# Modulation, tap building, second projections and the last tile rearranged in a streaming-encoder block

### What is the reference?

```python
def reference(x, c, ...):                       # x (1, 16384, 1024) f32, one layer
    mod = silu(c) @ w_ada + b_ada               # shift1, scale1, gate1, shift2, scale2, gate2
    h = LN(x) * (1 + scale1) + shift1
    z = h @ w_in + b_in                         # 1024 -> 7 * 1024
    a_val, a_gate, b_gb, b_gc, b_x, g_a, g_b = split(z)
    u = causal_depthwise_conv(a_val * sigmoid(a_gate), conv_a_w) + conv_a_b      # 31 taps
    y_a = silu(LN(u, ln_a_g, ln_a_b)) @ w_a_out + b_a_out
    v = b_gb * causal_depthwise_conv(b_gc * b_x, conv_b_w)                       # 3 taps
    y_b = v @ w_b_out
    out = (sigmoid(g_a) * y_a + sigmoid(g_b) * y_b) @ w_o + b_o
    x = LN(ALPHA * x + (1 + gate1) * out, ln1_g, ln1_b)
    h = LN(x) * (1 + scale2) + shift2
    f = square(relu(h @ w_up + b_up))                                            # 1024 -> 4096
    return LN(ALPHA * x + (1 + gate2) * (f @ w_down + b_down), ln2_g, ln2_b)
```

### What does the change do?

`modulate_tiles` gives the slices 0 to 4 to ACT and 5 to 7 to DVE, and is called in two parts, one group apart: the slices (5, 0, 6, 1, 2), then (7, 3, 4). The statistics and the normalisation of the last two tiles of block 0 (`ln0_part(7, 9)`) are issued two halves earlier. `build_wt(0)` and `build_wt(1)` (tap matrices) move from the end of the GLU to its groups 20 and 22. The second projections inside the up projection start at group 2 and come every 6.5 groups instead of at 4 and every 6; their transposes come 11 groups behind the projection instead of 13. Inside the merge the transposes of tiles 6 and 7 come one group later. The last tile of the last block does its second half of columns in two quarters of 256, each with its own residual and statistics.

```diff
-    def modulate_tiles(hT, r_hT, t0, t1, sc, sh, rm):
-        for kc in range(KC):
+    def modulate_tiles(hT, r_hT, t0, t1, sc, sh, rm, part=None):
+        for kc in (range(KC) if part is None else ((5, 0, 6, 1, 2), (7, 3, 4))[part]):
...
-            if kc < 5:
+            if kc >= 5:
                 dve.op(lambda e: e.tensor_scalar(view, view, ...
...
+        def mod(ip):
+            i, part = divmod(ip, 2)
+            modulate_tiles(h2T, r_h2T, 2 * i, 2 * i + 2, SC2, SH2, r_mod2, part)
...
         P1["trans"](5)
+        ln0_part(7, 9)
         half(2, 0, *w4)
         P1["trans"](6)
         scale(1)
         half(3, 0, *w4)
-        ln0_part(7, 9)
         half(0, 1, *w4)
         P1["trans"](7)
...
+                    if n_ in (20, 22):
+                        build_wt((n_ - 20) // 2)
                     glu_side(n_)
...
-        build_wt(0)
-        build_wt(1)
         if b > 0:
             put_halo(1, p, r_p)
...
         for t in range(NT):
+            if last and t == NT - 1:
+                break
             for q_ in range(4 - nq):
...
         if last:
-            e2(NT - 1, True)
+            t = NT - 1
+            e2(t - 1)
+            e3(t - 1)
...
+            dve.op(lambda e: e.tensor_copy(st3[:, 0, :], sl5[t]["st"][:, 0, :]), ...)
+            for h in range(2):
+                bk, o_ = (t, 0)[h], 512 + h * 256
+                grp = PEGroup(pe, bank_res[bk])
+                for q_ in range(4):
+                    wd, rd = tl[q_][0], tl[q_][1]
+                    for kc in range(KC):
+                        fc = q_ * 8 + kc
+                        grp.mm(bank_ap[bk][:, 0:256], fT[:, fc, t * 128:(t + 1) * 128], wd[:, kc, h * 256:(h + 1) * 256], ...)
+                os_ = slice(o_, o_ + 256)
+                dve.op(lambda e: e.tensor_tensor(gt[h][:, 0:256], bank_ap[bk][:, 0:256], g2b[:, os_], ALU.mult), ...)
+                dve.op(lambda e: e.tensor_tensor(x1[t][:, os_], gt[h][:, 0:256], x1[t][:, os_], ALU.add), ...)
+                dve.op(lambda e: e.bn_stats(st3[:, 1 + h, :], x1[t][:, os_]), ...)
+            dve.op(lambda e: e.bn_aggr(sl["mv"], st3), ...)
+            ln_sqrt(128, sl, eps2_t)
+            ln_recip(128, sl, nmr=False)
+            for h in range(2):
+                hs = slice(h * 512, (h + 1) * 512)
+                ln_affine_dve(x1[t][:, hs], ...)
+                out_events.append(sp.dma(drows(y, b, t)[:, hs], x1[t][:, hs], ...))
...
-            plan.add(min(9 * g + 14, 30), pp["mod"], g)
+            for part in range(2):
+                plan.add(min(9 * g + 14, 30) + part, pp["mod"], 2 * g + part)
...
-        p3_plan(pp, 2, 3, (1, 2, 4, 5, 7), 4)
+        p3_plan(pp, 2, 3, (1, 2, 4, 5, 7), 3, 1)

-    def p3_plan(pp, first, step, lags, mlag):
+    def p3_plan(pp, first, step, lags, mlag, late):
...
-            n = first + step * t
+            n = first + int(step * t)
...
-                plan.add(n + lag, pp[key], t)
+                plan.add(n + lag + (1 if key == "trans" and t >= 6 else 0) * late, pp[key], t)
             if t % 2 == 1 and t < 6:
-                plan.add(n + lags[4] + mlag, pp["mod"], t // 2)
+                for part in range(2):
+                    plan.add(n + lags[4] + mlag + part, pp["mod"], t - 1 + part)
...
-    p3_plan(H2[1], 4, 6, (2, 4, 7, 9, 13), 9)
+    p3_plan(H2[1], 2, 6.5, (2, 4, 7, 9, 11), 12, 0)
```

More of the change, by code:

```diff
@@ L661, in trans, with mod @@
             transpose_evac(xn[i % nxn], npart, r_xn[i % nxn], hT, r_hT[ri], dv, None if raw else (SC1, SH1, r_mod1), n_dve)
-        def mod(g):
-            modulate_tiles(hT, r_hT[1:], 3 * g, min(3 * g + 3, NT), SC1, SH1, r_mod1)
+        def mod(gp):
+            g, part = divmod(gp, 2)
+            modulate_tiles(hT, r_hT[1:], 3 * g, min(3 * g + 3, NT), SC1, SH1, r_mod1, part)
         return dict(hT=hT, r_hT=r_hT, load=load, stats=stats, root=root, norm=norm, trans=trans, mod=mod, n=len(tiles))
@@ L725, in trans @@
             dma_transpose(h2T[:, :, t * 128:(t + 1) * 128], h2n[t % 2], own("tr2_%d" % (t % 2)), [r_h2n[t % 2]], r_h2T[t])
-        def mod(i):
-            modulate_tiles(h2T, r_h2T, 2 * i, 2 * i + 2, SC2, SH2, r_mod2)
+        def mod(ip):
+            i, part = divmod(ip, 2)
+            modulate_tiles(h2T, r_h2T, 2 * i, 2 * i + 2, SC2, SH2, r_mod2, part)
         return dict(h2T=h2T, r_h2T=r_h2T, load=load, bias=bias, proj=proj, root1=root1, ln1=ln1, root2=root2, ln0=ln0, trans=trans, mod=mod, nx1=nx1)
@@ L969, in put_halo, with build_wt @@
                    reads=[r_halo[i]], writes=[x_ for y_ in rt for x_ in y_])
+        wt2, r_wt2 = [], []
+        def build_wt(q):
+            if q < 2:
+                wt2.append(sb(OFF_WT + q * 5120, [128, 4, LAGS, 128], BF16, "wt"))
+                r_wt2.append(newres("wt%d" % q, OFF_WT + q * 5120, 5120))
+            t = wt2[q % 2]
+            tab = wtab[:, q * 20:(q + 1) * 20, :].unsqueeze(2).broadcast_to([128, 20, GC, R])
+            msk = cmask[:, 0:128].rearrange("p (c q) -> p c q", q=R).unsqueeze(1).broadcast_to([128, 20, GC, R])
+            dve.op(lambda e: e.tensor_tensor(t.rearrange("p a m (c q) -> p (a m) c q", q=R), tab, msk, ALU.mult),
+                   reads=[r_wtab, r_cmask], writes=[r_wt2[q % 2]])
         def relay(j, c):
@@ L1020, in token_mix @@
         r_cb = [newres("cb%d" % q, OFF_CB + q * 2048, 2048) for q in range(16)]
-        wt2 = [sb(OFF_WT + i * 5120, [128, 4, LAGS, 128], BF16, "wt") for i in range(2)]
-        r_wt2 = [newres("wt%d" % i, OFF_WT + i * 5120, 5120) for i in range(2)]
         cbf = [sb(OFF_TMP + 6144 + i * 1024, [128, 512], BF16, "cbf") for i in range(4)]
@@ L1037, in flush_stats @@
                 del pend[0:2]
[L1039 to L1044, removed]
         def conv_chunk(q):
@@ L1377, in down @@
         if last:
-            e2(NT - 1, True)
+            t = NT - 1
+            e2(t - 1)
+            e3(t - 1)
+            q4 = sb(OFF_TQ + 3584, [128, 24], F32, "q4")
+            st3 = q4[:, 0:18].rearrange("p (a b) -> p a b", a=3)
+            sl = dict(mv=q4[:, 18:20], sd=q4[:, 20:21], res=newres("q4", OFF_TQ + 3584, 96))
+            rh = [newres("x1h%d" % h, offs[t] + h * 2048, 2048) for h in range(2)]
+            dve.op(lambda e: e.tensor_copy(st3[:, 0, :], sl5[t]["st"][:, 0, :]), reads=[sl5[t]["res"]], writes=[sl["res"]])
+            for h in range(2):
[5 more added lines that the diff above has]
+                        fc = q_ * 8 + kc
+                        grp.mm(bank_ap[bk][:, 0:256], fT[:, fc, t * 128:(t + 1) * 128], wd[:, kc, h * 256:(h + 1) * 256],
+                               [r_fT[fc][t // 4]] + rd, last=(fc == FC - 1))
+                os_ = slice(o_, o_ + 256)
+                dve.op(lambda e: e.tensor_tensor(gt[h][:, 0:256], bank_ap[bk][:, 0:256], g2b[:, os_], ALU.mult),
+                       reads=[bank_res[bk], r_g2], writes=[r_gt[h]])
+                dve.op(lambda e: e.tensor_tensor(x1[t][:, os_], gt[h][:, 0:256], x1[t][:, os_], ALU.add), reads=[r_gt[h], rh[1]], writes=[rh[1]])
+                dve.op(lambda e: e.bn_stats(st3[:, 1 + h, :], x1[t][:, os_]), reads=[rh[1], sl["res"]], writes=[sl["res"]])
+            dve.op(lambda e: e.bn_aggr(sl["mv"], st3), reads=[sl["res"]], writes=[sl["res"]])
+            ln_sqrt(128, sl, eps2_t)
+            ln_recip(128, sl, nmr=False)
+            for h in range(2):
+                hs = slice(h * 512, (h + 1) * 512)
+                ln_affine_dve(x1[t][:, hs], 128, sl, rh[h], bc[:, hs], bc[:, 1024 + h * 512:1536 + h * 512])
+                out_events.append(sp.dma(drows(y, b, t)[:, hs], x1[t][:, hs], own("yh%d" % h), reads=[rh[h]]))
         else:
```

### What did one profiled run look like?

The page is one execution under the profiler, slowest core; times in us unless marked ns, Lnnn a source line. Parts: engine busy times, 40 slices in busy tenths (PEclk is TensorE's granted clock), DMA queues, the critical chain, the costliest instruction groups (busy, mean ns, idle before and its releaser), DMA issues.

```text
span 1152.3 us, 18934 instructions; the slowest of 8 cores (1146.9 to 1152.3 us)
## 1 busy us (share of the span) xinstructions
PE 1092.9 (95%) x6516; PEld 568.6 (49%) x6516; DVE 668.3 (58%) x1136; ACT 412.9 (36%) x708; POOL 176.2 (15%) x159
## 2 busy tenths in 40 slices
PE   1689999999999999999999999989999999999996
PEld 1366776444446667644444444434444444444443
DVE  4538766945643267587787767776122682220576
ACT  2335445842342234584344643335200043430000
POOL 4004011011001010111321021210330000004200
PEclk9999999999999999999999999999999999999999
DMA  9999999979779763497886677756965399755712
GB/s 186 180 139 129 146 144 128 198 160 145 93 99 167 109 118 46 62 182 152 137 152 110 139 138 136 142 99 131 228 89 74 55 177 245 109 74 80 103 63 84
DMA packets 171453, 148.36 MB, mean 129 GB/s; under 512 B 54960, under 2 KB 159808, under 8 KB 171104
## 3 DMA queue, kind: packets, MB, share of 16 engines
q0 software_dynamic: 106736, 87.73, 56.0%
q1 hardware_dynamic: 64624, 59.43, 20.5%
HBM read 203.22 MB, written 16.79 MB: 191 GB/s over the span
## 4 chain that ended last, share of the span: by engine, by line
PE 71%; DVE 12%; ACT 6%; issue 5%; DMA 4%; POOL 1%; DVEq 0%; SPq 0%; ACTq 0%; POOLq 0%
PE bank L161 70%; DMA wb<-w_in 4%; DVE slot L500 3%; ACT nb L1109 2%; DVE cbuf L1101 2%; DVE x L515 1%; DVE x L696 1%; DVE x L517 1%; ACT L1227 1%; DMA bstage<-bc 1%; DVE h2T L603 1%; ACT sg L1227 1%; ACT sg L1181 1%; DVE tb L1240 0%; DVE fT L1282 0%
## 5 line engine op out<-in xcount | busy, mean ns | idle before, releaser
L161 PE MATMUL bank<-hT,wb 128*128 128x512 bf16 (+4 forms) x2112 | 386.4, 336 | 2.5 <-ACT sg L1181 1.7
L161 PEld LDWEIGHTS bank<-hT,wb 128*128 128x128 bf16 x2112 | 203.2, 98 | 158.9 <-issue 12.8
L161 PE MATMUL bank<-h2T,wb 128*128 128x512 bf16 x1024 | 223.5, 379 | 5.1 <-DVE x L696 5.1
L161 PE MATMUL bank<-wb,fT 128*128 128x512 bf16 x960 | 208.7, 379 | 0.0
L161 PEld LDWEIGHTS bank<-h2T,wb 128*128 128x128 bf16 x1024 | 99.8, 98 | 126.3 <-issue 7.1
L161 PEld LDWEIGHTS bank<-wb,fT 128*128 128x128 bf16 x960 | 93.9, 98 | 113.3
L1280 ACT ACTIVATE rr<-bank,pvec 128x512 bf16<-128x512 f32 x128 | 85.1, 683 | 109.5 <-PE bank L161 106.3
L1282 DVE TENSOR_TENSOR fT<-rr 128x512 bf16<-128x512 bf16 x128 | 64.6, 525 | 91.1 <-ACT rr L1280 91.1
L505 ACT ACTIVATE slot<-slot,eps 128x1 f32<-128x1 f32 (+1 forms) x65 | 18.2, 292 | 274.5 <-DVE slot L502 261.0
L1300 DVE TENSOR_TENSOR gt<-bank,g2b 128x512 f32<-128x512 f32 x32 | 21.9, 683 | 119.2 <-PE bank L161 119.2
L138 POOL DMA_DIRECT2D wb<-w_in x40 | 36.7, 948 | 303.5 <-PE bank L161 303.3
(11 more groups left out here) (118 smaller groups left out, 1119.6 us busy)
## 6 DMA issues: line engine op xcount, KB each, us to landing
wb<-w_in POOLq DMA_DIRECT2D x16, 1024.0 KB, 13.4
wb<-w_up POOLq DMA_DIRECT2D x16, 1024.0 KB, 13.9
wb<-w_down POOLq DMA_DIRECT2D x15, 1024.0 KB, 10.8
wada<-w_ada POOLq DMA_DIRECT2D x12, 1024.0 KB, 19.9
wb<-w_in POOLq DMA_DIRECT2D x24, 512.0 KB, 10.8
xt<-xs SPq DMA_DIRECT2D x16, 512.0 KB, 9.1
x<-xs SPq DMA_DIRECT2D x16, 512.0 KB, 5.7
x1d<-x SPq DMA_DIRECT2D x16, 512.0 KB, 4.2
```

Source lines behind the costliest of these rows:

```text
L161: inst = pe.h.matmul(out, lhsT, rhs, start=self.first, stop=last)
```

### How fast was the old version?

| what | value |
|---|---|
| time, median of 3 runs | 1155.52 us (1155.02 to 1156.23) |
| the profiled execution's own time | 1153.36 us |
| span of the slowest core in it (core 7) | 1152.3 us |
| spans of all cores | 1146.9 to 1152.3 us |
| PE busy | 1092.9 us (95%) |
| DVE busy | 668.3 us (58%) |
| ACT busy | 412.9 us (36%) |
| PE busy in 0 to 49 us | 15.90 us |
| PE busy in 49 to 64 us (first GLU) | 12.19 of 15.00 us |
| PE busy in 646 to 665 us (end of the merge of block 1) | 17.08 of 19.00 us |
| PE busy in 716 to 805 us (up projection of block 0) | 83.28 of 89.00 us |
| PE busy in 805 to 1143 us | 338.00 of 338.00 us |

### Did it help?

Change in run time: -0.64%.

The changed kernel takes 1148.27 us (median, 1147.1 to 1149.83) beside 1156.22 us of the kernel before: a ratio of 0.9936, 95% interval 0.9924 to 0.9948. In a few of all executions timed here the cores of one die ran at a lower granted clock and took longer (one of the five of before took 1251.2 us); medians here count them, while ratios, intervals and averages over executions leave them out. The profiled execution took 1148.27 us; its cores span 1141.7 to 1147.2 us, where those of before spanned 1146.9 to 1152.3 us.

The account below looks back on a forecast made before the run. TensorE bounds the kernel (busy 1092.9 of 1152.3 us), so only gaps can be gained: 4.5 + 1.6 + 1.8 + 0.8 = 8.7 us, less 1 us for new waits, gives 1155.5 - 7.7 = 1147.8 us; 8 in 10 between 1144.5 and 1152.5 us.

Parts of the forecast that it names:

- Up projection: Up projection: PE's 5.1 us of waits, in three pieces, for DVE's bank-emptying additions mostly close; 4.5 us counted.
- new waits: Up projection: transposes now come two groups behind h2n instead of four; 1 us taken off the gain.
- the modulation's five operations: Up projection: a modulation puts five operations, 2.16 us, into DVE's queue at once, so its bank-emptying additions come late.
- Merge: Merge: the last PE transpose waits 1.9 us for ACT's h2n; one group, 1.7 us, later it should not; 1.6 us.
- First GLU: First GLU: a transpose's 1.9 us wait for normalising the last two tiles closes, work moved into DVE's idle time; 1.8 us.
- taps: Tap matrices, built earlier in the GLU: a gap of PE closes; 0.8 us.
- last tile: End of kernel: almost nothing, DVE still occupied by the tile ahead, two quarters cost more fixed time; counted 0.
- The rival: ACT late with five modulations: each of eight second projections waits another 1.5 us; 1165 us; chance of slower 0.04.

### Why was the prediction right?

The main cause of the measured outcome: the change took out waits of TensorE, which sets the time, in two stages, the merge of block 1 (140.5 to 137.9 us) and the up projection of block 0 (144.7 to 142.4 us), 4.8 us together, and some 2.9 us at the two ends. The forecast was 1147.8 us, the kernel takes 1148.27 us. The mechanism was the forecast one, gaps of TensorE that close, but that the sum came within 0.5 us is luck: the up projection gave 1.2 us less than forecast, the merge 1.0 us more.

**Up projection: 4.5 us less 1 us for new waits; measured 2.3 us.** The waits for the additions that empty the second projections' banks did vanish, and the forecast named both means, the smaller modulation and the wider step. The runs give their shares. With the old modulation and the new step, the transposes kept 13 groups behind, the stage took 140.6 us: the step and its start are worth 4.1 us. The new modulation takes it to 139.0 us, another 1.6 us. The other way round, the new modulation alone takes the stage from 144.7 to 142.8 us, and the step then gives 3.8 us. So the gain without new waits was 5.7 us, not 4.5, and the modulation was the smaller part of it; the 5.7 us are the whole 5.1 us of those waits and the 0.6 us wait for h2n in the same stage, which the forecast left out. No run separates the start (group 2 instead of 4) from the step (6.5 instead of 6), or either from the modulation's place, which moved one group farther from its projection.

Why DVE was late there is only partly shown. The forecast blamed the modulation's five operations, 2.16 us at once. The traces show a second cause that it did not have and that no run tests alone: DVE's operation on fT (the squared result of the up projection), 0.42 us by itself, took 1.1 to 4.6 us where it ran into an addition of a bias on GpSimd. In this stage that cost DVE 13.3 us on five of the eight cores of the kernel before (10.8 us on three), 9.3 us with the new places and the old modulation, and 7.6 us with both. So part of what the places gave may come from moving these operations out of each other's way.

The failed size is the 1 us for transposes that come two groups behind h2n instead of four. With the distance put back alone, the stage fell from 142.4 to 139.0 us and the kernel took 1144.8 us, 0.991 of the kernel before: the short distance costs 3.4 us. It is a wait of 2.31 us on every core, and on four of the eight cores the granted clock fell to its lower level right behind it, which lengthened the next 48 matmuls, on two of them from 10.52 to 12.21 us. With the old modulation the same distance cost 5.6 us (146.2 against 140.6): there the new share of work does pay, by 3.7 us (146.17 against 142.45). Because of the short distance the new places added almost nothing to the new modulation: with the places of both stages put back, the kernel took 1148.05 us, 0.9945 of the kernel before, where the whole change reached 0.9936.

**Merge: 1.6 us; measured 2.6 us.** The transposes one group later remove the wait, as forecast; with the modulation put back and the later place kept the stage still took 137.9 us. But with the earlier place and the new modulation it took 138.3 us: either remedy takes out most of the wait, and the change applied both. The forecast counted 1.6 us of a wait of 1.9 to 2.1 us, and left out what can follow such a wait: on two cores, which took 141.8 and 141.9 us before against 139.8 to 140.2 us on the others, the granted clock fell behind it. On one of the two it averaged 0.83 over 10 us, where a core without the fall shows 1.00, and the next group of 8 matmuls took 3.18 instead of 1.89 us. With the wait the fall went too.

**First GLU 1.8 us, taps 0.8 us, last tile 0; measured 2.9 us together.** With all three put back the kernel took 1150.08 us, 0.9958 of the kernel before. The stretch to the first convolution was 33.3 us without the earlier taps and 32.2 us on average over the five kernels with them: 1.1 us. The last tile gave 0.3 us: the end behind the last matmul fell from 8.7 to 8.4 us, and the smaller matmuls cost PE 0.1 us. The tile ahead keeps DVE until after the first quarter is ready, as forecast; the shorter operations of the last quarter give the little that was gained. That leaves an estimate of 1.5 us for the earlier normalisation (2.9 less 1.1 and 0.3). Its wait was gone on all cores with the move and back on all with the move undone; its size is not settled further, since the first matmul on the modulated input came at 79.6 and at 82.5 us in two kernels with the normalisation at the place of before.

**The rival, that ACT would be late with five modulations,** did not come: ACT rose from 412.9 to 423.6 us busy, and before the late h2n it was idle for 1.07 us, waiting for DVE.

The page "Perfetto Trace Analysis" of the Trainium skill, in the section "Optimizing Scalar/DVE Operations", says that where ACT and DVE are not saturated but cause bubbles on other engines, breaking up instructions may let work complete sooner. This case bears on it only in part. The modulation's instructions kept their size, 128x256; they were issued at two places and shared otherwise, which gave 1.6 us in the up projection, and the earlier start and wider step of the projections gave more there, 4.1 us. The instructions that were broken up are those of the last tile, from 512 to 256 columns, and they gave 0.3 us.

### What carries over to other kernels?

When work is hung into the gaps of a running stage, the distance between a producer and the operation of the busy engine that needs it is a cost of its own: here, shortening it from four groups to two gave back 3.4 of 5.7 us. Two edits that aim at the same wait should be undone one at a time and crossed, since either may be enough, or one may only pay for damage that the other does. Where the end of the kernel waits for a queue that the tile ahead still occupies, halving the last tile's work buys little, here 0.3 us.

### What did the runs show that was not expected?

A fall of the clock came with a shorter stage, and the reason lies on two other engines. In the kernel before, cores 0, 2 and 4 took 143.4 us for the up projection, cores 1, 3, 6 and 7 took 145.4 us and core 5 took 145.9 us. The timeline of PE on core 0, then on core 1, then on core 5:

```profile
754.02 5.18 PE L161 MATMUL bank<-h2T,wb 128*128 128x512 bf16 x16 [2.31 <-DVE x L696]
759.04 3.62 PE L161 MATMUL bank<-wo,merged 128*128 128x512 bf16 x16
762.49 10.52 PE L161 MATMUL bank<-h2T,wb 128*128 128x512 bf16 x48
```

```profile
755.27 3.61 PE L161 MATMUL bank<-h2T,wb 128*128 128x512 bf16 x16 [2.31 <-DVE x L696]
...
770.82 3.61 PE L161 MATMUL bank<-h2T,wb 128*128 128x512 bf16 x16 [1.57 <-DVE x L696]
...
785.99 5.34 PE L161 MATMUL bank<-h2T,wb 128*128 128x512 bf16 x24 [1.19 <-DVE x L696]
791.96 0.61 PE L531 MATMUL bank<-ident,h2n 128*128 128x128 bf16 x8 [0.64 <-ACT h2n L717]
```

```profile
755.81 5.30 PE L161 MATMUL bank<-h2T,wb 128*128 128x512 bf16 x16 [2.30 <-DVE x L696]
...
771.88 3.61 PE L161 MATMUL bank<-h2T,wb 128*128 128x512 bf16 x16 [0.41 <-DVE x L696]
...
787.05 5.34 PE L161 MATMUL bank<-h2T,wb 128*128 128x512 bf16 x24 [1.19 <-DVE x L696]
```

All three waited 2.3 us. Core 0 then ran 16 matmuls in 5.18 instead of 3.61 us, with a granted clock of 0.68 on average, and the three later waits, 3.4 us on core 1, did not come. But core 5 had the same fall (0.67) and the later waits came all the same. What differs is one DVE operation on fT and the GpSimd addition near it, which starts when PE has released a weight buffer. DVE and POOL on core 0, then on core 1, then on core 5:

```profile
757.71 0.42 DVE L1282 TENSOR_TENSOR fT<-rr 128x512 bf16<-128x512 bf16 x1 [0.48 <-ACT rr L1280]
758.96 2.14 POOL L685 TENSOR_TENSOR x<-x,bob 128x1024 f32<-128x1024 f32 x1
```

```profile
757.74 3.66 DVE L1282 TENSOR_TENSOR fT<-rr 128x512 bf16<-128x512 bf16 x3
758.64 2.14 POOL L685 TENSOR_TENSOR x<-x,bob 128x1024 f32<-128x1024 f32 x1
```

```profile
759.50 2.96 DVE L1282 TENSOR_TENSOR fT<-rr 128x512 bf16<-128x512 bf16 x1 [0.48 <-ACT rr L1280]
760.03 2.14 POOL L685 TENSOR_TENSOR x<-x,bob 128x1024 f32<-128x1024 f32 x1
```

On core 0 the addition began after DVE was through; on cores 1 and 5 one operation on fT took about 3 us instead of 0.42 us beside it. Cores 2 and 4 are like core 0; cores 3, 6 and 7 are like core 1. With the same fall of the clock, core 5 took 2.5 us longer than core 0, which is what that one operation lost. In the up projection of block 0, over all seven kernels and eight cores, every operation on fT that took over 0.7 us (237 of them) overlapped a GpSimd addition and ended 0.3 us after it; the others took 0.42 us on average. No run moved the GpSimd additions alone; that is the experiment which is still missing.
